# Scores in three pairs of PSUM banks, weight scaling on GpSimd, attention halves turned in their own bank

**Trace summary.** One profiled execution on the slowest core, in us unless ns is written; L12 is line 12 of the kernel. 1 busy time (PEld: TensorE's weight loads), 2 busy tenths in 40 slices (PEclk: granted clock), 3 DMA queues, 4 the chain that ended last, 5 costly groups with the idle time before them and its releaser, 6 DMA issues.

```text
span 1037.6 us, 19876 instructions; the slowest of 8 cores (1025.3 to 1037.6 us)
## 1 busy us (share of the span) xinstructions
PE 872.6 (84%) x6746; PEld 496.6 (48%) x6820; DVE 686.6 (66%) x1042; ACT 552.9 (53%) x876; POOL 357.0 (34%) x399
## 2 busy tenths in 40 slices
PE   0279999887646688687997999999999999999993
PEld 0234444344325577674554555555555555555541
DVE  4345465463436589563797887876866866876786
ACT  1022443435357688684756555555555555555663
POOL 3012023020211111200002665664655655654673
PEclk9999999999977899989998999999999999999996
DMA  9996144240562955912430507006007007000223
GB/s 170 170 203 155 51 111 95 57 111 2 123 126 35 133 68 77 131 26 82 142 102 21 92 2 122 1 11 112 1 1 122 1 1 122 2 1 1 82 82 162
DMA packets 57027, 80.74 MB, mean 78 GB/s; under 512 B 4449, under 2 KB 41569, under 8 KB 56930
## 3 DMA queue, kind: packets, MB, share of 16 engines
q0 software_dynamic: 40512, 41.75, 26.5%
q1 hardware_dynamic: 16418, 37.73, 12.0%
HBM read 99.38 MB, written 8.39 MB: 104 GB/s over the span
## 4 chain that ended last, share of the span: by engine, by line
PE 62%; DVE 11%; DMA 9%; ACT 8%; issue 7%; POOL 1%; another core or an unknown queue 0%; DVEq 0%; ACTq 0%; POOLq 0%; SPq 0%
PE psbig L668 13%; PE psbig L675 13%; PE psbig L689 13%; PE psbig L481 11%; DMA sb_wm<-w_mod 4%; DMA sb_wmS<-w_mod 3%; PE psbig L636 3%; ACT sb_pT L757 3%; PE psbig L564 3%; PE psbig L596 2%; DVE sb_xm L1014 1%; DVE sb_pT L941 1%; DMA sb_bst<-btab 1%; DVE sb_gl L1002 1%; ACT sb_gl L792 1%
## 5 line engine op out<-in xcount | busy, mean ns | idle before, releaser
L1090 POOL TENSOR_TENSOR sb_vl<-sb_vl,sb_v 128x410 f32<-128x410 f32 (+1 forms) x110 | 120.8, 1098 | 283.6 <-DVE sb_vl L1008 283.6
L668 PE MATMUL psbig<-sb_h2T,sb_wupg 128*128 128x412 bf16 (+1 forms) x880 | 172.3, 339 | 1.1 <-DVE sb_gl L1005 1.1
L689 PE MATMUL psbig<-sb_wdn,sb_hid 128*128 128x512 bf16 x663 | 161.2, 384 | 12.3 <-POOL sb_hid L1097 9.1
L675 PE MATMUL psbig<-sb_h2T,sb_wupv 128*128 128x412 bf16 (+1 forms) x880 | 171.1, 337 | 0.0
L481 PE MATMUL psbig<-sb_hT,sb_win 128*128 128x512 bf16 (+3 forms) x655 | 135.0, 360 | 25.2 <-ACT sb_sg L724 4.8
L1097 POOL TENSOR_TENSOR sb_hid<-sb_sl,sb_vl 128x410 bf16<-128x410 f32 (+1 forms) x110 | 133.0, 1209 | 23.1 <-POOL sb_vl L1090 22.8
L757 ACT ACTIVATE sb_pT<-psbig 128x896 bf16<-128x896 f32 (+1 forms) x136 | 117.3, 903 | 36.2 <-PE psbig L596 33.6
L792 ACT ACTIVATE sb_gl<-psbig,sb_fcb,sb_fcw 128x410 f32<-128x410 f32 (+1 forms) x110 | 75.8, 689 | 102.8 <-PE psbig L668 102.8
L668 PEld LDWEIGHTS psbig<-sb_h2T,sb_wupg 128*128 128x128 bf16 x880 | 86.2, 98 | 75.6 <-issue 3.3
L1014 DVE TENSOR_TENSOR sb_xm<-psbig,sb_xm 128x1024 f32<-128x1024 f32 x96 | 116.0, 1216 | 6.8 <-PE psbig L689 6.8
L675 PEld LDWEIGHTS psbig<-sb_h2T,sb_wupv 128*128 128x128 bf16 x880 | 86.0, 98 | 67.3 <-issue 0.2
(11 more groups left out here) (128 smaller groups left out, 1191.3 us busy)
## 6 DMA issues: line engine op xcount, KB each, us to landing
sb_xt<-x SPq DMA_DIRECT2D x19, 512.0 KB, 4.9
sb_wm<-w_mod POOLq DMA_DIRECT2D x16, 512.0 KB, 7.8
sb_xr<-x SPq DMA_DIRECT2D x16, 512.0 KB, 3.7
out<-sb_xm SPq DMA_DIRECT2D x16, 512.0 KB, 2.6
sb_wupg<-w_up POOLq DMA_DIRECT2D x4, 1024.0 KB, 11.4
sb_wupv<-w_up POOLq DMA_DIRECT2D x4, 1024.0 KB, 15.5
sb_wdn<-w_down POOLq DMA_DIRECT2D x4, 1024.0 KB, 19.6
sb_bst<-btab SPq DMA_DIRECT2D x8, 448.0 KB, 8.1
```

The source lines that it names most:

```text
L668: mm = T.matmul(PS[bg][:, 0:no + 2], wupg[s][:, kc, i * 128:(i + 1) * 128], h2T[:, kc, o0:o0 + no + 2], start=(kc == 0), stop=(kc == 7))
L675: mm = T.matmul(PS[bg + 1][:, 0:no + 2], wupv[s][:, kc, i * 128:(i + 1) * 128], h2T[:, kc, o0:o0 + no + 2], start=(kc == 0), stop=(kc == 7))
L689: mm = T.matmul(PS[b0 + half][:, :], hid[:, i, t * 128:(t + 1) * 128], wdn[s][:, i, half * 512:(half + 1) * 512], start=(i == 0), stop=(i ...
L1090: G.tensor_tensor(vl[k][:, 0:no], vl[k][:, 0:no], v2[k][:, 0:no], ALU.add).then_inc(g_va, 1)
```

**Old kernel.**

| what | value |
|---|---|
| three timed runs | 1037.37, 1038.77, 1084.7 us; median 1038.77 |
| the profiled execution | 1038.63 us, span of its slowest core 1037.6 us |
| mean granted TensorE clock, by core | 0.959 to 0.966 |
| TensorE matmul, busy | 872.6 us (84%) |
| VectorE, busy | 686.6 us (66%) |
| ScalarE, busy | 552.9 us (53%) |
| GpSimd, busy | 357.0 us (34%) |
| first score matmul to the last pv matmul | 317.6 to 474.4 us |

**Computes.**

```python
mod = (c_act @ w_mod[l] + b_mod[l])[:, None, :]                 # (B, 1, 6D)
sh1, sc1, gt1, sh2, sc2, gt2 = jnp.split(mod, 6, axis=-1)
...
h = modulate(rms_norm(x, g_norm1[l]), sh1, sc1)
...
q, k, v, a, g = jnp.split(h @ w_in[l], SPLITS, axis=-1)
...
y_na = neighbourhood_attention(heads(q), heads(k), heads(v), k_c, v_c, key_tok, bias)
y_cv = conformer_conv(a, g, conv_w[l], conv_b[l], ln_g[l], ln_b[l])
x = x + gt1 * (jnp.concatenate([y_na, y_cv], axis=-1) @ w_out[l])
...
h2 = modulate(rms_norm(x, g_norm2[l]), sh2, sc2)
x = x + gt2 * conv_ffn(h2, w_up[l], ffn_conv_w[l], ffn_conv_b[l], w_down[l])
```

**Change tried.** The scores take three pairs of banks in rotation (0-1, 2-3, 6-7), and each `mod` step takes its turn in the same rotation; each use waits until the use three before it has been read. The order of the steps is the same for scores and values. The additive part of a modulation piece is now done by VectorE piece by piece. The 32 scalings of the output weights move from VectorE to GpSimd. Each half of a finished query tile (4 heads) is transposed by itself, in the unused columns of its own bank (4 or 5), the first half after head 6 of the same tile. A clearing of 64x512 bf16 on VectorE is written as 32-bit words.

```diff
@@ pv_steps
-    return [("pv", m)] + ([("ynorm", qt, h // 4)] if h in (3, 7) else []) + ([("yfin", qt - 1)] if h == 2 and qt else [])
+    return ([("pv", m)] + ([("ynorm", qt, h // 4)] if h in (3, 7) else []) + ([("yfin", qt - 1, 1)] if h == 2 and qt else [])
+            + ([("yfin", qt, 0)] if h == 6 else []))
@@ banks
-        def qk_banks(n):
-            return ((0, 1), (2, 3))[n % 2]
+        AUSES = [step for step in ORDER if step[0] in ("qk", "mod")]
+
+        def att_banks(use):
+            n = AUSES.index(use)
+            pair = (0, 2, 6)[n % 3]
+            if n < 3:
+                return pair, None, 0
+            kind, k = AUSES[n - 3]
+            if kind == "qk":
+                return pair, a_ex, k + 1
+            return (pair, v_gt, k + 1) if k < NGATE else (pair, v_m2, k - NGATE + 1)
@@ TensorE, mod
+                    b0, emptier, count = att_banks(step)
+                    if emptier is not None:
+                        q.wait_ge(emptier, count)
                     if k < NGATE:
                         q.wait_ge(a_cr, 1)
-                        q.wait_ge(v_gt, k)
                         for kc in range(8):
-                            mm = T.matmul(PS[7][:, 0:256], crep[:, kc, :], w[:, kc, :], start=(kc == 0), stop=(kc == 7))
+                            mm = T.matmul(PS[b0][:, 0:256], crep[:, kc, :], w[:, kc, :], start=(kc == 0), stop=(kc == 7))
@@ TensorE, qk
-                    q.wait_ge(a_ex, n - 1)
+                    if emptier is not None:
+                        q.wait_ge(emptier, count)
@@ TensorE, pv
                     q.wait_ge(v_on, 2 * qt - 1 + h // 4)
+                    q.wait_ge(v_yT, 2 * qt - 1 + h // 4)
@@ TensorE, yfin
-                    q.wait_ge(v_on, 2 * qt + 2)
-                    q.wait_ge(v_yT, qt)
-                    tps = PS[6].bitcast(BF16)
-                    for c in range(4):
-                        mm = T.transpose(tps[:, c * 128:(c + 1) * 128], on[qt % 2][:, c * 128:(c + 1) * 128], ident[:])
+                    q.wait_ge(v_on, 2 * qt + half + 1)
+                    tps = PS[4 + half].bitcast(BF16)
+                    for c in range(2):
+                        mm = T.transpose(tps[:, 520 + c * 128:648 + c * 128], on[qt % 2][:, (2 * half + c) * 128:(2 * half + c + 1) * 128], ident[:])
@@ VectorE
+                elif kind == "mod":
+                    k = step[1] - NGATE
+                    ch = 24 + 2 * k
+                    q.wait_ge(p_mod, k + 1)
+                    V.tensor_tensor(modT[:, ch:ch + 2, :], PS[att_banks(step)[0]][:, 0:4].rearrange("p (c t) -> p c t", t=2),
+                                    bmT[:, ch:ch + 2].unsqueeze(2).broadcast_to([128, 2, 2]), ALU.add).then_inc(v_m2, 1)
-                    V.memset(qT[64:128, :, cs], 0.0).then_inc(v_q0, 1)
+                    V.memset(qT[64:128, :, cs].bitcast(F32), 0.0).then_inc(v_q0, 1)
-                    V.tensor_copy(yT[:, 0:4, qt * 128:(qt + 1) * 128],
-                                  PS[6].bitcast(BF16)[:, 0:512].rearrange("p (c t) -> p c t", t=128)).then_inc(v_yT, 1)
-                elif kind == "wscale":
-                    V.tensor_tensor(wout[:, kc, o:o + 256], wout[:, kc, o:o + 256], gt1b[:, o:o + 256], ALU.mult).then_inc(v_ws, 1)
+                    V.tensor_copy(yT[:, 2 * half:2 * half + 2, qt * 128:(qt + 1) * 128],
+                                  PS[4 + half].bitcast(BF16)[:, 520:776].rearrange("p (c t) -> p c t", t=128)).then_inc(v_yT, 1)
@@ GpSimd
+                elif kind == "wscale":
+                    kc, o = step[1] // 4, (step[1] % 4) * 256
+                    q.wait_ge(d_wout, 32)
+                    q.wait_ge(v_gt, 4)
+                    G.tensor_tensor(wout[:, kc, o:o + 256], wout[:, kc, o:o + 256], gt1b[:, o:o + 256], ALU.mult).then_inc(g_ws, 1)
```

More of the change, by code:

```diff
@@ L167, in schedule @@
             out += [("load", 0)]
-    out += pv_steps(NQ * 8 - 1) + [("yfin", NQ - 1)]
+    out += pv_steps(NQ * 8 - 1) + [("yfin", NQ - 1, 1)]
     assert not mods
@@ L402, in build @@
             sem("v_" + n) for n in ("init", "mod", "A1", "A2", "gt", "xn", "hm", "h", "k", "u", "kc", "vc")]
-        v_w4, v_ln, v_ws, v_qb, v_q0, v_pb, v_rec, v_on, v_yT = [
-            sem("v_" + n) for n in ("w4", "ln", "ws", "qb", "q0", "pb", "rec", "on", "yT")]
+        v_w4, v_ln, v_m2, v_qb, v_q0, v_pb, v_rec, v_on, v_yT = [
+            sem("v_" + n) for n in ("w4", "ln", "m2", "qb", "q0", "pb", "rec", "on", "yT")]
         v_h20, v_xh, v_xm, v_rst2, v_hm2, v_h2, v_ds = [sem("v_" + n) for n in ("h20", "xh", "xm", "rst2", "hm2", "h2", "ds")]
         v_g1, v_gl, v_vl, v_dn, v_fin = [sem("v_" + n) for n in ("g1", "gl", "vl", "dn", "fin")]
-        g_ms, g_rst, g_qb, g_va, g_hid, g_ms3, g_rst3 = [
-            sem("g_" + n) for n in ("ms", "rst", "qb", "va", "hid", "ms3", "rst3")]
+        g_ms, g_rst, g_ws, g_qb, g_va, g_hid, g_ms3, g_rst3 = [
+            sem("g_" + n) for n in ("ms", "rst", "ws", "qb", "va", "hid", "ms3", "rst3")]
         ORDER = schedule()
@@ L498, in pe @@
                     q.wait_ge(d_wm[k % 2], 16 * (k // 2 + 1))
+                    b0, emptier, count = att_banks(step)
+                    if emptier is not None:
+                        q.wait_ge(emptier, count)
                     if k < NGATE:
                         q.wait_ge(a_cr, 1)
-                        q.wait_ge(v_gt, k)
                         for kc in range(8):
-                            mm = T.matmul(PS[7][:, 0:256], crep[:, kc, :], w[:, kc, :], start=(kc == 0), stop=(kc == 7))
+                            mm = T.matmul(PS[b0][:, 0:256], crep[:, kc, :], w[:, kc, :], start=(kc == 0), stop=(kc == 7))
                         mm.then_inc(p_row, 1)
                     else:
-                        q.wait_ge(v_gt, NGATE)
                         for sub in range(2):
-                            col = 2 * ((k - NGATE) * 2 + sub)
                             for kc in range(8):
-                                mm = T.matmul(PS[7][:, col:col + 2], w[:, kc, sub * 128:(sub + 1) * 128], ccb[:, kc, :],
+                                mm = T.matmul(PS[b0][:, 2 * sub:2 * sub + 2], w[:, kc, sub * 128:(sub + 1) * 128], ccb[:, kc, :],
                                               start=(kc == 0), stop=(kc == 7))
@@ L580, in pe @@
                     kts, nl, _ = keys_of(qt)
-                    hc, b0 = h // 2, qk_banks(n)[0]
+                    hc = h // 2
+                    b0, emptier, count = att_banks(step)
                     if n == 0:
@@ L609, in pe @@
                 elif kind == "yfin":
-                    qt = step[1]
-                    q.wait_ge(v_on, 2 * qt + 2)
-                    q.wait_ge(v_yT, qt)
-                    tps = PS[6].bitcast(BF16)
-                    for c in range(4):
-                        mm = T.transpose(tps[:, c * 128:(c + 1) * 128], on[qt % 2][:, c * 128:(c + 1) * 128], ident[:])
+                    qt, half = step[1:]
+                    q.wait_ge(v_on, 2 * qt + half + 1)
+                    tps = PS[4 + half].bitcast(BF16)
+                    for c in range(2):
+                        mm = T.transpose(tps[:, 520 + c * 128:648 + c * 128], on[qt % 2][:, (2 * half + c) * 128:(2 * half + c + 1) * 128], ident[:])
                     mm.then_inc(p_fin, 1)
                 elif kind == "oh":
-                    q.wait_ge(v_yT, NQ)
+                    q.wait_ge(v_yT, 2 * NQ)
                     q.wait_ge(a_yc, 4 * NCB)
-                    q.wait_ge(v_ws, 32)
+                    q.wait_ge(g_ws, 32)
                     q.wait_ge(v_A2, 1)
@@ L753, in act @@
                     n = step[1]
-                    w, b0 = (keys_of(n // 8)[1] + 2) * 128, qk_banks(n)[0]
+                    w, b0 = (keys_of(n // 8)[1] + 2) * 128, att_banks(step)[0]
                     q.wait_ge(p_qk, n + 1)
@@ L846, in dve @@
                     q.wait_ge(p_row, n + 1)
-                    V.tensor_tensor(dst[:, o:o + 256], PS[7][:, 0:256], dst[:, o:o + 256], ALU.add).then_inc(v_gt, 1)
+                    V.tensor_tensor(dst[:, o:o + 256], PS[att_banks(step)[0]][:, 0:256], dst[:, o:o + 256], ALU.add).then_inc(v_gt, 1)
+                elif kind == "mod":
[4 more added lines that the diff above has]
+                                    bmT[:, ch:ch + 2].unsqueeze(2).broadcast_to([128, 2, 2]), ALU.add).then_inc(v_m2, 1)
                 elif kind == "modB":
[L849 to L852, removed]
+                    q.wait_ge(v_m2, len(MODS) - NGATE)
                     V.tensor_copy(SH2[:], modT[:, 24:32, 0]).then_inc(v_mod, 1)
@@ L949, in dve @@
                     q.wait_ge(v_rec, 2 * qt + half + 1)
-                    q.wait_ge(p_fin, qt - 1)
+                    q.wait_ge(p_fin, 2 * qt - 3 + half)
                     V.tensor_tensor(on[qt % 2][:, half * 256:(half + 1) * 256].rearrange("p (h e) -> p h e", e=64),
@@ L953, in dve @@
                 elif kind == "yfin":
-                    qt = step[1]
-                    q.wait_ge(p_fin, qt + 1)
```

(13 more changed lines are left out.)

**After the run.** The kernel now needs 0.98% more time.

The changed kernel takes 1047.83 us (median; 1047.73 to 1048.93) beside 1038.07 us for the kernel before on the same chip: ratio 1.0098, 95% interval 1.0081 to 1.0116. It is slower by about 10 us. That is less than 2%, but it lies outside the predicted range and on the other side. Medians here are over all timed runs, and ratios over the fast runs alone, since some runs fall into a slower state at a lower granted clock; so a ratio can differ a little from the quotient of two medians.

What follows compares the result with a forecast made beforehand. ScalarE's exp was taken to bound the attention stage: 136 uses, at least about 125 us. Gains of 4 us, 1 to 2 us and about 1 us were summed as 1038.8 - 6 = 1033 us, range 1025 to 1038.5.

Steps and rivals of the forecast that it cites:

- VectorE loses the 32 scalings ... about 1 us more: Attention stage, VectorE: 13.4 us of scalings and about 3 us of clearing go away, helping the same uses, about 1 us.
- the shorter clearings: VectorE, attention stage: about half of each 485 ns clearing saved, an estimate of 3 us, within the 1 us gain.
- the way to the other side: Attention stage: GpSimd's scalings hold up VectorE and delay weight loads, modulation pieces make scores wait; 1043 us, no own chance.
- the modulation pieces in the rotation: Attention stage: pieces in the banks' rotation make scores wait for VectorE; 16 pieces at 0.3 us net, ending at 1043 us.
- a chance of 0.96: Whole kernel: time within 2% of before; faster by over 2% had 0.03, slower by over 2% 0.01.
- a wait of values for it, both early enough: Attention stage: second copy per query tile on VectorE and values' wait for it come early enough; no time given.
- the third pair: Scores: a pair free one use earlier removes TensorE's waits for ScalarE; 4 us over 360-420 us, 1 to 2 elsewhere.
- The stops for weights: 345-360 and 435-450 us: TensorE still stops for weights, with 8 and 10 exps before; not removed, no gain.

**Why the prediction was wrong.**

**The main cause.** The kernel became slower because GpSimd's scalings of the output weights stop VectorE's products of the exp result with the bias table. With the scalings on GpSimd as the only change the kernel took 1056.37 us against 1040.97 (ratio 1.0165); the whole change with the scalings put back on VectorE took 1040.12 (ratio 1.000). In the trace one product that takes 0.49 us otherwise stood for 4.55 us, while GpSimd ran 7 scalings. Values wait for the product, scores wait behind the values in TensorE's order, and exp waits for the scores: 34 exps in 45 us instead of 43 on the slowest core.

**The step that failed: "VectorE loses the 32 scalings ... about 1 us more".** The prediction counted the move as 13.4 us taken off a busy engine and gave it, with the shorter clearings, 1 us of gain. It summed busy time by engine, and its sum has no term for one engine stopping the other. It did name GpSimd's holding up of VectorE as the way to the other side, but put a number only on the modulation pieces in the rotation, 16 at 0.3 us or 1043 us in all, a price that no row of the profile before gives. The move alone cost about 17 us. The scores' waits for VectorE's part of the modulation pieces, which that price was for, came to 2.0 to 3.6 us per core in the changed kernel and can't be its loss, since they are there with the scalings put back too. That the time stayed within 2%, as was expected with a chance of 0.96, says nothing for the mechanism: it moved the other way.

**What kind of conflict it is.** With GpSimd clearing memory in place of scaling, at the same places and for about as long (650 ns each), no product was longer than 0.5 us and the kernel took 1041.97 us against 1038.56 (ratio 1.0051). So what stops a product with two operands in SBUF is a GpSimd instruction that reads SBUF; a clearing only writes it. With the remaining 0.5% went copies from SBUF to SBUF, which did wait for the writes (4.02 us instead of 0.3); whether they cost it wasn't tried. VectorE instructions that take their large operand from PSUM weren't touched: in the changed kernel, on its slowest core, the 34 normalizations took 424 to 425 ns throughout and the 34 copies out of PSUM 276 to 292. On the eight cores 6 such normalizations and 24 such copies ran wholly beside scalings, in their usual time. The Trainium skill says this, in "SBUF — State Buffer", section "Who interferes with whom": "A DVE instruction with two SBUF inputs contends with a GpSimd instruction that reads SBUF, not with one that only writes it", and it has copies in a mode with two ports contend with any GpSimd instruction. The traces agree on the first; they fit the second, though they don't show in which mode the copies ran. The page, in section "SBUF: two separate sides", also gives the ports to the instruction that starts first for the whole of it, so that the other waits for one instruction; here the wait was longer, through 6 or 7 of them (4.55 us, where one scaling is 0.68), and the measurement decides.

**Why it cost so much.** The scalings came in rows. GpSimd takes them behind a weight load for which it waits up to 6 us, and then nothing holds it back. With each scaling made to wait for a product, the longest product was 1.67 us and the kernel took 1039.18 us against 1038.56. The price lay in the rows, not in the 32 scalings as such. In that run VectorE was relieved of 13.4 us of work, of which longer products took some 7 us back (544 to 554 ns instead of 489, 120 times), and the time was the same within 0.2%. So the relief that the prediction counted as a gain gave none that can be measured.

**A second step that failed: "a wait of values for it, both early enough".** The prediction put nothing in its sum for the values' wait for VectorE's copy of a turned half. With the scalings put back and three pairs of banks for the scores that wait is 15 to 17 us on every core. VectorE does the copy behind the product of the use that follows the waiting one, so values that were ready wait for one more exp and product. With the copy put ahead of that product the wait fell to 1.0 to 1.5 us and the kernel went from 1040.12 to 1035.04 us. On two pairs, with nothing else changed, the same turned halves were free (1041.05 against 1040.97): the wait for the copy was 7.5 us there, and TensorE's wait for exp fell from 11.1 to 8.2 us on the same core.

**What was right.** TensorE's wait for exp ahead of scores was 11.1 us before and 1.0 us in the changed kernel (each on its slowest core), and 5 to 6 us were given to the third pair for it. With both obstacles away, that is the scalings on VectorE and the copy put ahead, the rest of the change gave 1035.04 against 1040.97 us (ratio 0.9955, 0.9933 to 0.9978), or 2 to 7 us, where 6 us were forecast. That is the size expected of the third pair, but in a kernel with an order of the copy that the change doesn't have, and how much of it is the third pair and how much the clearing in 32-bit words (485 to 272 ns each) wasn't measured apart. The stops for weights stayed as said: 9 exps from 345 to 360 us and 9 from 435 to 450 us.

**What stays open.** The scalings on GpSimd cost 17 us in the kernel before but only 10 us within the whole change, although the rest of the change is worth nothing without them (ratio 1.000). TensorE's granted clock fits this: on the slowest core it was 0.77 in all four windows of 15 us from 375 to 435 us with the scalings alone, against 1.00, 0.81, 0.85 and 1.00 with the whole change, and the means of the eight cores are 0.80, 0.73, 0.76 and 0.89 against 0.90, 0.74, 0.88 and 0.97. Whether the third pair or the clock makes the difference wasn't tried.

**What to carry to other kernels.**

Before work is moved from VectorE to GpSimd, look at what runs beside it on VectorE: here instructions with two operands in SBUF stopped while GpSimd read SBUF (0.49 us became 4.55), and those fed from PSUM didn't. If it is moved all the same, make every piece wait for the VectorE instruction that matters, so that GpSimd can't run a row of pieces ahead. When a buffer is added so that an engine may run ahead, check each new wait against the faster engine: one that was hidden behind the old wait can become the limit, and the place of a small copy in one engine's order decided 5 us here.

**What the runs showed of the hardware.**

- The product stayed stopped across several GpSimd instructions, and even across a clearing that stood between two rows of scalings (2 scalings, a clearing, 5 scalings: one product of 4.55 us). It was let through near the end of the row; with waits between the scalings it got its turn within 1.67 us.
- A pause of TensorE cost more than itself. The windows of the kernel after, on core 5, around two stops behind delayed products:

```profile
384.00:389.00 5.00, 4.54 (x80) 3.87 (x78) 3.68 (x11) 4.54 (x6) 2.01 (x3) 1.00 0.09 13
389.00:392.70 3.70, 0.54 (x9) 0.36 (x7) 3.70 (x2) 1.19 (x2) 3.70 (x7) 0.97 1.05 134
392.70:396.00 3.30, 3.07 (x46) 2.86 (x47) 2.79 (x7) 1.25 (x2) 0.42 (x1) 0.52 0.02 5
396.00:397.90 1.90, 1.90 (x49) 1.84 (x45) 0.59 (x3) 1.63 (x3) 1.04 (x2) 1.00 0.00 0
397.90:402.70 4.80, 0.12 (x3) 0.00 (x0) 4.77 (x3) 1.49 (x2) 4.80 (x8) 1.00 0.86 109
402.70:406.00 3.30, 3.23 (x41) 3.26 (x42) 2.57 (x7) 1.57 (x2) 0.25 (x1) 0.50 0.00 0
```

After 3.7 us with 0.54 us of matmuls the granted clock is 0.52 of full speed for the next 3.3 us, that is nearly all of it at the lower level of 1.2 GHz; in the stop itself it was still 0.97. The same is seen after the stop that ends at 402.7 us (1.00 in it, 0.50 after it). Five score matmuls took 0.72 us there and 0.44 at full speed, by the timeline.
